# A decoder layer on eight cores: query and key heads turned by DMA instead of TensorE

## What was changed

The four transposes on TensorE and ScalarE's copy out of PSUM are gone, for queries and keys. SyncE instead waits until a block is rotated and starts one transposing DMA from `qb` or `kb` to `qTa` or `kT`, both in SBUF. ScalarE's (and for stored key blocks VectorE's) next write to the buffer waits for that DMA, and so do the scores. The pieces of the cache copy that were started in the attention stage are now started in the feed-forward stage, five instead of three at a time; those of the gate stage stay as they are. The transposes of the sample rows stay on TensorE.

```diff
@@ TensorE
+        def att_first(g, n):
+            return all(att_of(g, i) is None for i in range(n))
-            def head_T(src, sig, key):
-                bank(2)
-                for h in range(4):
-                    ins = e.transpose(out=psb(2)[:, h * 128:(h + 1) * 128], in_=src[:, h * 128:(h + 1) * 128], identity=identb)
-                ins.then_inc(*sig.tick(*key))
             def att_scores(g, n, qi):
-                e.wait_ge(*a_kT.at(g, n - 1))
+                if att_first(g, n):
+                    for i in range(2):
+                        e.wait_ge(*i_qT[i].at(g, 6 + i))
+                e.wait_ge(*i_kT.at(g, n - 1))
@@ TensorE, query blocks (the same after the eighth)
-                    if qi >= 1:
-                        e.wait_ge(*d_q.at('q', g, qi - 1))
-                        head_T(qb[(qi - 1) % 2], p_qT, (g, qi - 1))
-                        free[2] = a_qT.at(g, qi - 1)
@@ TensorE, key blocks
                         proj(1, g, cur, 'v').then_inc(*p_v.tick(g, n))
-                        e.wait_ge(*d_k.at('kb', g, n))
-                        head_T(kb, p_kT, (g, n))
-                        free[2] = a_kT.at(g, n)
@@ ScalarE
-            def head_T(dst, sig, asig, key):
-                e.wait_ge(*sig.at(*key))
-                e.copy(out=dst, in_=v3(psb(2)[:, 0:512], 4)).then_inc(*asig.tick(*key))
                     e.wait_ge(*p_q.at(g, qi))
+                    if qi >= 2 or g < 2:
+                        e.wait_ge(*i_qT[qi % 2].at(*((g, qi - 2) if qi >= 2 else (g + 1, qi + 6))))
                     rest_of_heads(v3(qb[qi % 2], 4), qi % 2).then_inc(*a_q.tick(g, qi))
-                    if qi >= 1:
-                        head_T(qTa[:, qi - 1, :, :], p_qT, a_qT, (g, qi - 1))
                         if slot is None:
+                            if n >= 1 or g < 2:
+                                e.wait_ge(*i_kT.at(*((g, n - 1) if n else (g + 1, len(kv_blocks(g + 1)) - 1))))
                             rest_of_heads(v3(kb, 4), 0).then_inc(*a_k.tick(g, n))
-                        head_T(kT[n % 3], p_kT, a_kT, (g, n))
@@ SyncE
                 for qi in range(8):
-                    if qi % 4 == 3:
-                        copy_piece(1, *p_qT.at(g, qi - 1))
+                    e.wait_ge(*d_q.at('q', g, qi))
+                    e.dma_start_transpose(out=qTa[:, qi, :, :], in_=qb[qi % 2]).then_inc(*i_qT[qi % 2].tick(g, qi, by=16))
                 for n in range(len(blks) + 1):
+                    if n < len(blks):
+                        e.wait_ge(*d_k.at('kb', g, n))
+                        e.dma_start_transpose(out=kT[n % 3], in_=kb).then_inc(*i_kT.tick(g, n, by=16))
                     if (g, n) in OUT_BLOCKS:
-                        e.wait_ge(*d_k.at('add', g, n))
                         e.dma_start(out=kp[g][rows, :], in_=kst[slot]).then_inc(*o_kst[slot].tick(g, n, by=16))
-                    if n % 4 == 1:
-                        copy_piece(1, *(p_kT.at(g, n) if n < len(blks) else p_dn.at(g, 7)))
@@ SyncE, feed-forward
             for hs in range(1, NHS - 1):
-                copy_piece(3, *p_d.at(hs - 1, 7, 3))
+                copy_piece(5, *p_d.at(hs - 1, 7, 3))
```

More of the change, by code:

```diff
@@ L489, in _build @@
         p_k = sig('pe_k')
-        p_kT = sig('pe_kT')
         p_lnorm = sig('pe_lnorm')
@@ L497, in _build @@
         p_q = sig('pe_q')
-        p_qT = sig('pe_qT')
         p_s = sig('pe_s')
@@ L519, in _build @@
         a_k = sig('act_k')
-        a_kT = sig('act_kT')
         a_lnorm = sig('act_lnorm')
@@ L531, in _build @@
         a_q = sig('act_q')
-        a_qT = sig('act_qT')
         a_s = sig('act_s')
@@ L587, in _build @@
         i_ident = sig('in_ident')
+        i_kT = sig('in_kT')
         i_mb = sig('in_mb')
+        i_qT = sigs('in_qT', 2)
         i_state = sigs('in_state', 2)
@@ L912, in pe_program @@
                             ln_step(qi - 4)
-                e.wait_ge(*d_q.at('q', g, 7))
-                head_T(qb[1], p_qT, (g, 7))
-                free[2] = a_qT.at(g, 7)
                 e.wait_ge(*w_k.at(g))
@@ L1327, in act_program @@
                             ln_step(qi - 4)
-                head_T(qTa[:, 7, :, :], p_qT, a_qT, (g, 7))
                 for n in range(len(blks) + 1):
```

## The computation

```python
h = rms_norm(x, g_mix)
z = h @ w_in                        # [glu | q | k | v | gate_conv | gate_attn]
u = glu[..., :D_CONV] * sigmoid(glu[..., D_CONV:])
q = rope(z[q columns], pos)         # 12 heads of 128, rotary on the first 32
k = rope(z[k columns], pos)
v = z[v columns]
conv_out, new_conv = conv_branch(u, ...)          # depthwise 31, LayerNorm, silu, w_pw
# three groups of 4 heads, (window, dilation) = (128, 1), (512, 4), (2048, 16)
o_att, new_k, new_v = attend(q, k, v)  # each block of 128 queries sees its own and the previous key block
attn_out = o_att @ w_o_att
x = x + (sigmoid(gate_conv) * conv_out + sigmoid(gate_attn) * attn_out) @ w_out
hf = rms_norm(x, g_ffn)
x = x + (silu(hf @ w_gate) * (hf @ w_up)) @ w_down
y = rms_norm(x, g_final)
```

## Where the time went without the edit

| | before |
|---|---|
| median (lowest, highest) | 2073.93 us (2071.88, 2146.13) |
| the profiled execution's own time | 2073.61 us |
| its span, slowest core | 2072.0 us |
| span of the eight cores | 2064.1 to 2072.0 us |
| mean granted TensorE clock | 0.993 to 0.996 |
| TensorE busy | 2007.5 us, 97% |
| VectorE, ScalarE, GpSimd busy | 731.8, 449.5, 70.2 us |
| TensorE on the chain that ended last | 88% of the span |
| hardware DMA queue | 90.06 MB, 16.2% of 16 engines |
| software DMA queue | 137.84 MB, 40.6% of 16 engines |

### Its profile

How to read it: one execution, slowest core, us unless ns; L and a number is a source line. 1 busy time by engine, 2 the same in 40 slices (tenths; PEclk the granted TensorE clock), 3 DMA queues, 4 the chain that set the end, 5 groups by cost and what they waited for, 6 DMA issues and landing times.

```text
span 2072.0 us, 34294 instructions; the slowest of 8 cores (2064.1 to 2072.0 us)
## 1 busy us (share of the span) xinstructions
PE 2007.5 (97%) x13650; PEld 1257.7 (61%) x13650; DVE 731.8 (35%) x1187; ACT 449.5 (22%) x862; POOL 70.2 (3%) x126
## 2 busy tenths in 40 slices
PE   7889989999999999999999999999999999999998
PEld 4556656645545666666788656656556565565653
DVE  5567662213322322222234142341432414324126
ACT  3466563322224211111024000000000000000013
POOL 0000000000000000000000000000000000000000
PEclk9999999999999999999999999999999999999999
DMA  9617413297495999653843747648467355343324
GB/s 248 125 54 163 97 57 88 81 167 137 93 168 87 177 192 155 130 84 62 158 99 58 127 86 119 115 89 142 90 114 127 63 97 94 62 89 67 75 43 164
DMA packets 48353, 230.09 MB, mean 111 GB/s; under 512 B 9693, under 2 KB 22093, under 8 KB 32813
## 3 DMA queue, kind: packets, MB, share of 16 engines
q0 software_dynamic: 28128, 137.84, 40.6%
q1 hardware_dynamic: 20070, 90.06, 16.2%
HBM read 349.99 MB, written 59.99 MB: 198 GB/s over the span
## 4 chain that ended last, share of the span: by engine, by line
PE 88%; DMA 4%; ACT 3%; DVE 2%; issue 2%; SPq 0%; DVEq 0%; ACTq 0%
PE ps L1067 30%; PE ps L781 15%; PE ps L886 15%; PE ps L1094 15%; DMA arena<-xext 4%; PE ps L659 3%; PE ps L1030 3%; PE ps L1011 1%; ACT arena L1133 1%; PE ps L743 1%; PE ps L814 1%; PE ps L1086 1%; PE ps L789 1%; PE ps L791 0%; PE ps L806 0%
## 5 line engine op out<-in xcount | busy, mean ns | idle before, releaser
L1067 PE MATMUL ps<-arena 128*128 128x348 bf16 (+1 forms) x4224 | 622.5, 311 | 1.2 <-DVE arena L1751 1.2
L1067 PEld LDWEIGHTS ps<-arena 128*128 128x128 bf16 x4224 | 412.7, 98 | 210.2 <-issue 1.3
L781 PE MATMUL ps<-arena 128*128 128x512 bf16 x1568 | 353.9, 381 | 0.3 <-issue 0.3
L886 PE MATMUL ps<-arena 128*128 128x348 bf16 (+1 forms) x2112 | 311.6, 311 | 0.0
L1094 PE MATMUL ps<-arena 128*128 128x512 bf16 x1408 | 305.8, 379 | 0.0
L781 PEld LDWEIGHTS ps<-arena 128*128 128x128 bf16 x1568 | 186.1, 122 | 138.4 <-issue 5.0
L886 PEld LDWEIGHTS ps<-arena 128*128 128x128 bf16 x2112 | 205.9, 98 | 105.3
L1809 DVE TENSOR_TENSOR arena<-ps,arena 128x348 bf16<-128x348 f32 x132 | 68.6, 519 | 547.5 <-PE ps L1067 547.5
L1821 DVE TENSOR_TENSOR arena<-ps,arena 128x512 f32<-128x512 f32 x320 | 220.1, 691 | 69.9 <-PE ps L1094 69.4
L1094 PEld LDWEIGHTS ps<-arena 128*128 128x128 bf16 x1408 | 136.9, 98 | 167.9 <-issue 4.2
L1435 ACT ACTIVATE arena<-ps 128x348 f32<-128x348 f32 x132 | 60.6, 459 | 811.1 <-PE ps L1067 811.1
(11 more groups left out here) (207 smaller groups left out, 1209.7 us busy)
## 6 DMA issues: line engine op xcount, KB each, us to landing
arena<-wgu POOLq DMA_DIRECT2D x44, 1024.0 KB, 9.1
arena<-wgate POOLq DMA_DIRECT2D x16, 1408.0 KB, 16.5
arena<-w_down POOLq DMA_DIRECT2D x11, 2048.0 KB, 29.9
arena<-xext SPq DMA_DIRECT2D x19, 1024.0 KB, 17.1
arena<-wqkv POOLq DMA_DIRECT2D x8, 2048.0 KB, 18.2
kso<-ck SPq DMA_DIRECT2D x16, 1022.0 KB
vso<-cv SPq DMA_DIRECT2D x16, 1022.0 KB
arena<-wglu POOLq DMA_DIRECT2D x8, 1024.0 KB, 13.6
```

Of the source, the lines that this page charges most:

```text
L781: ins = e.matmul(PS[b][:, :], lhsT=lhs_block(g, blk, k), rhs=qkv_w(c)[:, k, :], start=(k == 0), stop=(k == KC - 1))
L886: ins = e.matmul(out, lhsT=g4_w(n)[:, k0 + k, :], rhs=rhs, start=(k == 0), stop=(k == nk - 1))
L1067: ins = e.matmul(PS[b][:, 0:nc_], lhsT=gu_w(n)[:, a, k, :], rhs=hfT[:, k, c0:c0 + nc_], start=(k == 0), stop=(k == KC - 1))
```

## Timing with the edit

Change in run time: +1.9%.

The changed kernel took 2114.2 us (median; 2109.75 the lowest) against 2072.9 us before: a ratio of 1.0194, 95% interval 1.0156 to 1.0232. It is 41 us slower.

What follows compares the result with a forecast made beforehand. TensorE was taken to bound the stage touched; 16 to 20 us removed, some 4 us of new waits and nothing for moved copies summed to -14 us: 2060 us, 8 times in 10 between 2046 and 2130.

Steps and rivals of the forecast that it cites:

- What is removed: Attention stage: TensorE's transposes of 61 blocks, 9 to 13 us, and its 6.7 us idle ahead of them; together 16 to 20 us.
- The new waits, 4 us: Attention stage: transposed blocks land in 3 to 4 us, mostly hidden; last scores and blocks meeting weight loads wait, some 4 us.
- The strongest way to the other side: Transposing DMA in many small pieces, 11 us a block, single key buffer: 150 us or so added, about 2200 us; slower by over 2%: 0.32.
- The moved copies: Feed-forward stage: cache copies moved there cost nothing, as its weights are prefetched four tiles ahead.

## Afterwards

### Why the prediction was wrong

I forecast 2060 us, 14 us faster than before. The kernel took 2114.2 us, 41 us slower: inside the wide range of 2046 to 2130 us, but on the wrong side of no change.

**The main cause.** Query blocks handed to the DMA while GpSimd's weight and cache loads fill the DMA engines land in 20 to 25 us, key blocks behind a single weight in 10 to 11, where 2.4 us is usual; a block has two buffers (queries) or one (keys) to wait in, and TensorE's projections stop. With those loads cut (the projection weights of the last two groups to a sixteenth, the first gate weights to an eleventh, the cache pieces to a quarter or less) and all else as changed, the kernel took 2051.4 us, and the kernel before with the same cut 2070.1 us: the change gains 18.7 us when nothing is in the way, and loses 41 us when the loads are.

**What is removed: right.** I put the transposes and TensorE's waits for them at 16 to 20 us. With cut loads the attention stage took 452.5 us with TensorE's transposes and 432.2 us with DMA, 20.3 us less, at the upper end. On core 7 TensorE's waits in the stage fell by 8.2 us, from 20.0 to 11.8, and its busy time by 10.9 us, from 431.8 to 420.9: 0.18 us for each of the 61 blocks, within the 0.14 to 0.2 of the forecast.

**The new waits, 4 us: the step that failed.** The prediction took 3 to 4 us for a block to land, from the 2.0 us in which 256 KB stores land, so that nearly all would hide; the last scores of each group and "blocks that meet a weight load" were to wait, for some 4 us in all. It named the blocks that became the cost and mis-sized them: on core 7 TensorE's waits in the stage were 11.8 us with the loads cut and 64.3 us with them whole, 52.5 us in place of 4. Undisturbed, a block does land in 2.4 us. But 2.0 us was a median over 13 key stores, and the value store at the place that matters was another. The DMA issues of the kernel before, 400 to 425 us:

```profile
q0 software_dynamic: 112, 1.84, 42.1%
q1 hardware_dynamic: 256, 0.46, 5.3%
...
arena<-wqkv POOLq DMA_DIRECT2D x2, 2048.0 KB, 25.3
arena<-ckT POOLq DMA_DIRECT2D x4, 512.0 KB, 47.2
kp<-arena SPq DMA_DIRECT2D x1, 256.0 KB, 2.0
vp<-arena SPq DMA_DIRECT2D x1, 256.0 KB, 15.7
```

The key store, issued just ahead of the burst, landed in 2.0 us; the value store, issued into it between the two weights, in 15.7, which is 0.2 us behind the landing of the first weight. Nobody waited for it, so it cost nothing. The changed kernel sends what TensorE needs next over the same queue, into the same burst.

Against the kernel before, core 7's stage grew by 40.1 us: 44.3 us more of waits (20.0 to 64.3), less 4.2 us of TensorE's busy time (431.8 to 427.6). The transposes alone had taken 10.9 us off that; the other 6.7 us came back, as the same 2716 matmuls took 420.9 us with the loads cut and 427.6 with them whole. The lower clock behind each stall is in it (4.72 against 3.46 us for a projection); nothing else was isolated. The forecast had no term for this.

The Trainium skill bears on how this comes about: "DMA: Bandwidth & Descriptors", under "Queues, rings and completion order", has each DMA engine take turns between queues packet by packet. The rows above have GpSimd's queue in packets of 16 KB (1.84 MB in 112), beside which a block of 128 KB goes in small pieces. By that rule a quarter of the pieces need not mean a quarter of the turns, as several small pieces can go in one; the trace is compatible with this (first landings of 18.4 and 20.1 us in rows of 1 KB, 22.4 and 24.1 in pieces of 256 bytes), but the profile counts every piece of a block as a packet (544), and no run here shows the turns themselves.

**The strongest way to the other side: right in direction, wrong in its mechanism.** I had named many small pieces, 11 us for every block, and the single key buffer. The pieces are there, 512 for a block, but undisturbed they take 2.4 us, and with plain, untransposed rows of 1 KB in their place the kernel still took 2106.8 us; the small pieces are worth 11.8 us of the attention stage. The key blocks were the smaller part: with only the queries back on TensorE the stage was 28.1 us shorter, and 9.9 us over the kernel before. Not every block was slow, but a few were very slow.

**Transposing is not slower to land than copying: not a step of the prediction, but shown.** The same 256-byte pieces copied plainly took 2115.7 us against 2114.2. The Trainium skill, "Advanced Engine Details and Errata", under "X-Bar Transpose (TRN2)", says that transposing DMAs on trn2 are as fast as ordinary ones; this trace agrees, with 2.4 against 2.3 us for a block on a quiet DMA.

**The moved copies: right.** I counted nothing for them. Gates and feed-forward took 312.1 and 940.8 us before, 312.2 and 940.9 after, and the kernel that gained 18.7 us had them moved too. What their leaving the attention stage did there was not isolated.

### What to carry to other kernels

When work goes from an engine to a DMA, its price is not the median landing time but the landing time at the moment at which it is issued: look for a transfer of the same queue at the same place, even one that nobody waits for (here a store that had taken 15.7 us against a median of 2.3 for its kind). Then compare that with the buffers behind it, and place big prefetches so that they do not stand in the DMA engines when a small urgent transfer comes; here that is advice and not a result, as no run moved the loads. Clearing copies from the blocks' own queue did not help enough here, as the burst was in another.

### What the runs showed of the hardware

- A DMA of 128 KB between SBUF buffers landed in 2.4 us (transposing), 2.3 us (plain, 256-byte pieces) or 2.0 us (plain, rows of 1 KB; median of all 61) on a quiet DMA. Handing it over kept SyncE's queue for 1.18, 0.60 and 0.47 us.
- Issued 9 to 12 us after two loads of 2 MB, with four of 512 KB behind them, had been put in on another queue, it landed in 20 to 25 us (transposing or 256-byte pieces) or 17 to 22 us (rows of 1 KB), on all eight cores.
- That landing followed the second of the two 2 MB loads put in ahead of it, by 2.5 to 4.2 us in 256-byte pieces, transposed or not, and by 0.2 us in rows. In the kernel before, a 256 KB store issued between the two loads landed 0.2 us behind the first.
- TensorE's granted clock fell to 0.73 in a stretch in which it was busy 9.75 of 23 us, and a projection of 16 matmuls right behind a wait of 7.3 us took 4.72 us at a granted clock of 0.74, in place of 3.46 at 1.00.
